# Order and queues of the first loads, a buffer of its own for the last mixer tile, y of tiles 11 to 15 on another queue, wider final stores

### What does this kernel compute?

```python
h = concat([meta_tokens, x])                       # (272, 2048)
hn = rms_norm(h, norm_mix)
u = (hn @ w_in).reshape(272, 128, 16)              # 128 groups of 16 channels
# each group: a diagonal complex recurrence with 64 states, input matrix b, output matrix c
x_t = abar * x_(t-1) + bbar @ u_t
y_t = real(c @ x_t) + d_skip * u_t
z = gelu(y)
vg = z @ w_glu                                     # (272, 4096)
h = h + vg[:, :2048] * sigmoid(vg[:, 2048:])
hn = rms_norm(h, norm_ffn)
# router: best of 4 groups, then the best 2 of its 8 experts, weights gates[t, e]
for e in range(32):
    hid = silu(hn @ w_gate[e]) * (hn @ w_up[e])    # 512 wide
    out += gates[:, e] * (hid @ w_down[e])
h = h + out
return rms_norm(h, norm_final)[16:]
```

### Which lines change?

The first loads all go over SP: meta tokens, x in two transfers of 128 rows and not eight of 32, the first unit of w_in, b, c, the second unit of w_in. The two waits ahead of w_in go. The T matrix of tile 15 gets a buffer of its own (`t_last`), and its fetch no longer waits for the y product of tile 13. y of tiles 11 to 15 is written and read on SP, each tile by a DRAM buffer of its own, placed in SP's order behind the k and u traffic of the same iteration. The final stores are four of 128 rows by half a row.

```diff
@@ -60,6 +60,7 @@
 UNIT = 4096
 EPS = 1e-6
 ROUND = 12582912.0
+Y_SP = 11
 TWO_PI = 6.2831845
 INV_2PI = 1.0 / (2.0 * math.pi)
 EXP_FLOOR = -32.0
@@ -146,6 +147,7 @@
         small = [y_sb[i // 8].rearrange("p g c -> p (g c)")[:, NS * (i % 4):NS * (i % 4) + NS] if i % 8 < 4
                  else s5b(NS) for i in range(16)]
         gain_rows = s5b(P)
+        t_last = s5b(GT, P)
         rs_u = s5b(T)
 
         nat = carver(REG3, CONST)
@@ -265,7 +267,7 @@
 
 
         u_dram = [nc.dram_tensor(f"u_dram{i}", (P, T), F32).ap() for i in range(2)]
-        y_dram = [nc.dram_tensor(f"y_dram{i}", (P, N), F32).ap() for i in range(2)]
+        y_dram = [nc.dram_tensor(f"y_dram{i}", (P, N), F32).ap() for i in range(2 + KT - Y_SP)]
         k_dram = [nc.dram_tensor(f"k_dram{i}", (H, GT, L * H), F32).ap() for i in range(2)]
         x_steps = a["x"].rearrange("b (c s) d -> (b s) c d", s=L)
         w_in = a["s5_w_in"].rearrange("a (k p) (n w) -> p (a n) k w", p=P, w=256)
@@ -296,6 +298,9 @@
         def flat(v):
             return v.rearrange("p g c -> p (g c)")
 
+        def t_of(m, j):
+            return t_last if isinstance(m, int) and m == KT - 1 else t_sb[j % 2]
+
         def z_of(m):
             return zT[:, bass.ds(m, 1), :].rearrange("p a t -> p (a t)")
 
@@ -316,14 +321,15 @@
 
         @block.sync
         def _(sp):
-            for s in range(L):
-                t, r0 = s // 4, (s % 4) * CR
-                sp.dma_start(h_nat[r0:r0 + CR, t, :], x_steps[s]).then_inc(s_h[t], 16)
             sp.dma_start(h_nat[0:META, 2, :], a["meta_tokens"]).then_inc(s_h[2], 16)
-            sp.wait_ge(s_par, 16 * 2)
-            sp.wait_ge(s_cpar, 16 * 2)
-            for n in range(2):
-                sp.dma_start(in_slot(n), w_in[:, n]).then_inc(ring[n], 16)
+            for t in range(2):
+                sp.dma_start(h_nat[:, t, :], x_steps[4 * t:4 * t + 4]).then_inc(s_h[t], 16)
+            sp.dma_start(in_slot(0), w_in[:, 0]).then_inc(ring[0], 16)
+            sp.dma_start(b_raw[:, 1], a["s5_b_im"].rearrange("a g n h -> (a g) n h")).then_inc(s_par, 16)
+            sp.dma_start(b_raw[:, 0], a["s5_b_re"].rearrange("a g n h -> (a g) n h")).then_inc(s_par, 16)
+            sp.dma_start(c_nat[:, :, 0, :], a["s5_c_re"].rearrange("a g h n -> (a g) h n")).then_inc(s_cpar, 16)
+            sp.dma_start(c_nat[:, :, 1, :], a["s5_c_im"].rearrange("a g h n -> (a g) h n")).then_inc(s_cpar, 16)
+            sp.dma_start(in_slot(1), w_in[:, 1]).then_inc(ring[1], 16)
 
 
             def u_send(m, j):
@@ -341,19 +347,19 @@
                                  u_dram[j % 2].rearrange("(g h) (s c) -> s h g c", g=GT, s=L)[s]
                                  ).then_inc(s_uch, 16)
 
-            def y_send(m, j, done):
+            def y_send(m, j):
 
 
                 sp.wait_ge(s_yev, m + 1)
-                need(sp, s_ych, (m - 1) * (16 * GT))
-                sp.dma_start(y_dram[j % 2], flat(y_sb[j % 2])).then_inc(done, 16)
-
-            def y_fetch(m, j, done):
-
+                sp.dma_start(y_dram[2 + m - Y_SP], flat(y_sb[j % 2])).then_inc(s_ylout, 16)
+
+            def y_fetch(m, j):
+
+                sp.wait_ge(s_ylout, (m - Y_SP + 1) * 16)
                 for g in range(GT):
                     sp.dma_start(z_of(m)[H * g:H * g + H].rearrange("h (t c) -> h t c", t=L),
-                                 y_dram[j % 2].rearrange("(t h) (g c) -> g h t c", t=L, g=GT)[g]
-                                 ).then_inc(done, 16)
+                                 y_dram[2 + m - Y_SP].rearrange("(t h) (g c) -> g h t c", t=L, g=GT)[g]
+                                 ).then_inc(s_ylast, 16)
 
             def k_send(m, j):
 
@@ -381,13 +387,12 @@
                     k_send(m + 2, j + 2)
                 if m + 3 < KT:
                     u_fetch(m + 3, j + 3)
-
-            y_send(KT - 1, KT - 1, s_ylout)
-            sp.wait_ge(s_ylout, 16)
-            y_fetch(KT - 1, KT - 1, s_ylast)
-
-            sp.wait_ge(s_ych, (KT - 1) * (16 * GT))
-            sp.wait_ge(s_ylast, 16 * GT)
+                if m >= Y_SP:
+                    y_send(m, j)
+                    y_fetch(m, j)
+
+            sp.wait_ge(s_ych, Y_SP * (16 * GT))
+            sp.wait_ge(s_ylast, (KT - Y_SP) * (16 * GT))
             for i in range(2):
                 sp.dma_start(in_slot(2 + i), w_glu[:, 1 + 8 * i]).then_inc(ring[2 + i], 16)
 
@@ -448,13 +453,12 @@
                              ).then_inc(s_gf, 16)
 
             def store(also):
-                for s in range(L):
-                    t, r0 = s // 4, (s % 4) * CR
-                    sp.wait_ge(s_o, t + 1)
-                    if also:
-                        sp.wait_ge(s_oa, t + 1)
-                    sp.dma_start(out_steps[s], f_out[r0:r0 + CR, t, :]).then_inc(s_out, 16)
-                sp.wait_ge(s_out, 16 * L)
+                half = slice(0, D // 2), slice(D // 2, D)
+                for t in range(NT):
+                    for h, ready in ((0, s_oa if also else s_o), (1, s_o)):
+                        sp.wait_ge(ready, t + 1)
+                        sp.dma_start(out_steps[4 * t:4 * t + 4, :, half[h]], f_out[:, t, half[h]]).then_inc(s_out, 16)
+                sp.wait_ge(s_out, 16 * 2 * NT)
 
             expert_pass(0)
             sp.wait_ge(s_count, 1)
@@ -497,8 +501,6 @@
             pool.iota(iota, pattern=[[1, SL]], base=0, channel_multiplier=0,
                       allow_small_or_imprecise_dtypes=True).then_inc(s_const, 1)
 
-            pool.dma_start(c_nat[:, :, 0, :], a["s5_c_re"].rearrange("a g h n -> (a g) h n")).then_inc(s_cpar, 16)
-            pool.dma_start(c_nat[:, :, 1, :], a["s5_c_im"].rearrange("a g h n -> (a g) h n")).then_inc(s_cpar, 16)
             pool.wait_ge(s_cpar, 16 * 2)
             pool.tensor_scalar(c_nat[:, :, 2, :], c_nat[:, :, 0, :], -1.0, None, ALU.mult).then_inc(s_cneg, 1)
             pool.tensor_scalar(c_nat[:, :, 1, :], c_nat[:, :, 1, :], -1.0, None, ALU.mult).then_inc(s_cneg, 1)
@@ -515,15 +517,18 @@
             pool.wait_ge(s_bct, 16)
             for i in range(2):
                 pool.memset(t_sb[i], 0.0).then_inc(s_tz, 1)
+            pool.memset(t_last, 0.0).then_inc(s_tz, 1)
 
             def t_fetch(m, j):
 
-                pool.wait_ge(s_tz, 2)
+                pool.wait_ge(s_tz, 3)
                 need(pool, s_tin, m * (16 * L))
                 pool.wait_ge(s_kout, (m + 1) * (16 * 4))
-                need(pool, s_y, m - 1)
+                if m < KT - 1:
+                    need(pool, s_y, m - 1)
+                into = t_of(m, j)
                 for q in range(L):
-                    pool.dma_start(t_sb[j % 2][H * q:H * q + H, :, P - H * (q + 1):P],
+                    pool.dma_start(into[H * q:H * q + H, :, P - H * (q + 1):P],
                                    k_dram[j % 2][:, :, 0:H * (q + 1)]).then_inc(s_tin, 16)
 
             def y_send(m, j):
@@ -542,13 +547,10 @@
 
             for m in range(KT):
                 t_fetch(m, m)
-                if m >= 3:
+                if 3 <= m < Y_SP + 3:
                     y_fetch(m - 3, m - 3)
-                if m >= 2:
+                if 2 <= m < Y_SP + 2:
                     y_send(m - 2, m - 2)
-            y_fetch(KT - 3, KT - 3)
-            y_send(KT - 2, KT - 2)
-            y_fetch(KT - 2, KT - 2)
 
 
             def residuals(it):
@@ -578,8 +580,6 @@
             for i, name in enumerate(("norm_mix", "norm_ffn", "s5_d")):
                 act.dma_start(gain_rows[KT * i:KT * i + KT], a[name].rearrange("a (k p) -> (a k) p", p=P)
                               ).then_inc(s_gains, 16)
-            act.dma_start(b_raw[:, 0], a["s5_b_re"].rearrange("a g n h -> (a g) n h")).then_inc(s_par, 16)
-            act.dma_start(b_raw[:, 1], a["s5_b_im"].rearrange("a g n h -> (a g) n h")).then_inc(s_par, 16)
             act.dma_start(g_moe, a["norm_ffn"].rearrange("a (p k) -> p (a k)", p=P)).then_inc(s_gmoe, 16)
 
             act.wait_ge(s_ang, 1)
@@ -608,7 +608,10 @@
             def y_copy(m, j):
 
                 act.wait_ge(s_yt, m + 1)
-                need(act, s_yout, (m - 1) * 16)
+                if isinstance(m, int) and m - 2 >= Y_SP:
+                    act.wait_ge(s_ylout, (m - 1 - Y_SP) * 16)
+                else:
+                    need(act, s_yout, (m - 1) * 16)
                 act.activation(y_sb[j % 2].rearrange("p (i b) c -> p b i c", b=2),
                                bank[7][:, 2 * P:4 * P].rearrange("p (b i c) -> p b i c", b=2, i=4),
                                ACT.Copy).then_inc(s_yev, 1)
@@ -687,9 +690,9 @@
 
             def gelu(i):
 
-                act.wait_ge(s_ych, min(4 * i + 4, KT - 1) * (16 * GT))
-                if i == 3:
-                    act.wait_ge(s_ylast, 16 * GT)
+                act.wait_ge(s_ych, min(4 * i + 4, Y_SP) * (16 * GT))
+                if 4 * i + 4 > Y_SP:
+                    act.wait_ge(s_ylast, (4 * i + 4 - Y_SP) * (16 * GT))
```

(4 more changed lines are left out.)

### Where does the old version spend its time?

How to read it: one execution, slowest core, us unless ns; L and a number is a source line. 1 busy time by engine, 2 the same in 40 slices (tenths; PEclk the granted TensorE clock), 3 DMA queues, 4 the chain that set the end, 5 groups by cost and what they waited for, 6 DMA issues and landing times.

```text
span 1478.5 us, 20358 instructions
## 1 busy us (share of the span) xinstructions
PE 1399.5 (95%) x8089; PEld 850.5 (58%) x8089; DVE 429.7 (29%) x804; ACT 251.7 (17%) x567; POOL 160.5 (11%) x307
## 2 busy tenths in 40 slices
PE   4999999799999999999999999999999999999995
PEld 2788888588888844544544544445445444453442
DVE  5789998101010311211211211112112111121013
ACT  4545556200000100000000000000000000000013
POOL 2137776400000000000000000000000000000000
PEclk9999999799999999999999999999999999999998
DMA  8156666469345278999999999999999999999993
GB/s 234 21 136 167 158 166 176 135 196 387 115 133 208 114 303 343 424 424 428 425 425 428 423 429 425 426 429 425 426 429 423 429 426 424 429 424 424 414 424 106
DMA packets 120551, 476.07 MB, mean 322 GB/s; under 512 B 29600, under 2 KB 84736, under 8 KB 87072
## 3 DMA queue, kind: packets, MB, share of 16 engines
q1 hardware_dynamic: 93888, 447.38, 75.2%
q10 hardware_dynamic: 17472, 17.93, 4.0%
q0 software_dynamic: 9136, 10.03, 3.3%
HBM read 467.81 MB, written 7.47 MB: 321 GB/s over the span
## 4 chain that ended last, share of the span: by engine, by line
PE 59%; DMA 27%; DVE 7%; issue 3%; POOL 1%; ACT 1%; SPq 1%; DVEq 0%; POOLq 0%; ACTq 0%
DMA arena<-in_moe_w_down 25%; PE bank L1140 19%; PE bank L1166 14%; PE bank L1053 13%; PE bank L849 3%; PE bank L1096 2%; PE bank L1111 2%; DMA arena<-in_meta_tokens 1%; PE bank L1219 1%; PE bank L840 1%; DVE arena L1445 1%; DVE arena L1452 1%; DVE arena L1443 1%; PE bank L966 1%; DVE arena L1438 1%
## 5 line engine op out<-in xcount | busy, mean ns | idle before, releaser
L1140 PE MATMUL bank<-arena 128*64 128x512 f32 x2048 | 447.7, 595 | 4.6 <-issue 3.0
L1140 PEld LDWEIGHTS bank<-arena 128*64 128x64 f32 x2048 | 148.9, 137 | 288.2 <-issue 286.2
L1166 PE MATMUL bank<-arena 128*64 128x512 f32 x960 | 209.3, 594 | 17.2 <-DMA arena<-in_moe_w_down 17.1
L1670 DVE TENSOR_TENSOR arena<-arena,bank 128x512 f32<-128x512 f32 x120 | 82.6, 688 | 444.4 <-PE bank L1111 444.4
L1053 PE MATMUL bank<-arena 128*128 128x256 f32 x896 | 196.8, 380 | 0.0
L1053 PEld LDWEIGHTS bank<-arena 128*128 128x128 f32 x896 | 169.2, 190 | 22.4
L849 PE MATMUL bank<-arena 128*128 128x272 f32 x512 | 151.1, 420 | 3.2 <-issue 3.2
L1166 PEld LDWEIGHTS bank<-arena 128*64 128x64 f32 x960 | 70.3, 137 | 145.7 <-issue 145.4
L1096 PE MATMUL bank<-arena 128*128 128x128 f32 x1024 | 119.7, 275 | 0.0
L1096 PEld LDWEIGHTS bank<-arena 128*128 128x128 f32 x1024 | 116.9, 192 | 0.8 <-issue 0.8
L1111 PE MATMUL bank<-arena 128*128 128x256 f32 x480 | 115.9, 392 | 0.0
(11 more groups left out here) (198 smaller groups left out, 909.8 us busy)
## 6 DMA issues: line engine op xcount, KB each, us to landing
arena<-in_moe_w_gate SPq DMA_DIRECT2D x64, 2048.0 KB, 18.9
arena<-in_moe_w_up SPq DMA_DIRECT2D x64, 2048.0 KB, 23.4
arena<-in_moe_w_down SPq DMA_DIRECT2D x64, 2048.0 KB, 26.0
arena<-in_s_w_glu SPq DMA_DIRECT2D x14, 2048.0 KB, 13.1
arena<-in_s_w_in ACTq DMA_DIRECT2D x6, 2048.0 KB, 10.5
arena<-in_s_w_in SPq DMA_DIRECT2D x2, 2048.0 KB, 11.2
arena<-in_s_w_glu ACTq DMA_DIRECT2D x2, 2048.0 KB, 11.4
u_dram<-arena SPq DMA_DIRECT2D x16, 136.0 KB, 2.0
```

What stands on the lines that cost most here:

```text
L1140: last = pe.matmul(bank[j % 2][SL * i:SL * i + SL, :], xg[:, KT // 2 * half + k, SL * (j % 2):SL * (j % 2) + SL], gu_slot((2 * g + i) % 8) ...
L1166: last = pe.matmul(bank[4 + c % 2][SL * i:SL * i + SL, :], hid[i][:, f, :], dn_slot(u % 8)[:, f % 2, 512 * c:512 * c + 512], start=(f == 0 ...
L1670: dve.tensor_tensor(two_k, two_k, bank[6 + k % 2][:, :], ADD).then_inc(s_acc, 1)
```

### How fast was the old version?

| | |
|---|---|
| median of 3 runs | 1476.82 us (1476.8 to 1478.25) |
| the profiled execution | 1480.23 us, span 1478.5 us |
| mean granted clock of PE | 0.989 |
| PE busy | 1399.5 us (95%) |
| VectorE (DVE), ScalarE (ACT), GpSimd (POOL) busy | 429.7, 251.7, 160.5 us |
| moved by DMA | 476.07 MB, mean 322 GB/s |
| chain that ended last | PE 59%, DMA 27%, DVE 7%, issue 3% |

### What was predicted before the run?

It took the GLU from 285 us as matmul-bound, then experts alternating fixed matmul blocks and a sliding wait for down weights; front 6.5, mixer's end 3.5 and stores 2 make 12 us off 1476.8: 1464.8 us, range 1460 to 1471.

### What happened to the run time?

Slower: a run takes 2.4% more time than it did.

The change made the kernel slower: 1512.43 us, median of 4 runs (1507.74 to 1515.99), against 1477.13 us before (1476.8 to 1478.25) on the same chip. The ratio is 1.0236, 95% interval 1.0207 to 1.0264.

What follows compares the result with a forecast made beforehand.

Steps and rivals of the forecast that it cites:

- x in by about 10 us, w_in by 16: Front of the kernel: in the new order of loads x should be in by about 10 us and w_in by about 16.
- The four wider stores save 2 us: End of the kernel: eight store issues take 6.81 us; four wider ones, scalar halves first, should save 2 us.
- The order of the loads saves 6.5 us: Front: earlier x and w_in let the first product start near 29.6 us and not at 36.28, 6.5 us off.
- their 13.4 us: Front: the transposes take 13.4 us, paced by ScalarE, so they end near 27 us.
- The 3.23 us: Front: PE's wait until 36.28 us before the first product, taken as a wait for the first w_in unit.
- said to end at 28.44 and barely move: Front: VectorE's nat4 copies, which the first product also stands behind, end at 28.44 us and barely move.
- The mixer's end gives 3.5 us: Mixer's end: y on SP and T's own buffer end the last fetch some 4 us earlier; 3.5 us counted, cap 3.9.
- the last k would slip 5 to 6 us: Mixer's end: k's last send, behind y on SP, slips 5 to 6 us, about what the free GpSimd queue gives back.
- After 285 us nothing swallows a shift: GLU and experts: matmul-bound from 285 us, and the 30.37 us wait for down weights slides along, so no gain is swallowed.
- The strongest way to the other side: Case for slower: SP's queue makes T 8 us late, C's 256-byte pieces delay w_in 1 and stacks; 1480 us, chance 0.02.

### Why was the prediction wrong?

The forecast was 12 us faster, 1464.8 us; the kernel became 35 us slower. The main cause is the shape of the widened transfers of x and of the output. Their DRAM side has an outermost dimension of 4, and they ran on 4 of the 16 DMA engines: the share of engines busy stood at 0.25 once the other loads had drained (71 to 86 GB/s), and all through the stores (55 to 105 GB/s), with exactly four packets under way for about nine tenths of these stretches. x landed at 39.2 us, where all first loads had been in at 18.5 us, and the stores ended 27.0 us after the last vector steps began, where it had been 11.6. With x alone put back to eight transfers of 32 rows the kernel took 1489.11 us (one run), 23.3 less than the changed kernel; with the stores put back as well, 1474.87 us, another 14.2 less. Conversely the kernel before with only x widened took 1509.32 us (one run) against 1477.77. Halving the outermost dimension to 2, in transfers of half the size, gave a share of 0.13 and 1522.67 us (one run), so in these transfers the number of engines followed the outermost dimension and not the size. What was not tried is a transfer of 128 rows with another dimension outermost.

Point by point:

- *x in by about 10 us, w_in by 16.* This is the step that failed first. The two times were set without a row or a rate, and without asking how a 128-row transfer from a pattern of 4 by 32 rows is divided over the DMA engines. x took until 39.2 us. w_in landed 42.2 us after its issue at 2.68, although twelve engines stood idle from 24 to 36 us (share 0.26). Of its 2048 packets 1536 started before 20 us and the last 512, four sixteenths, from 36.9 us on; that fits four of sixteen equal shares standing behind x on x's four engines. Up to the last vector steps 20.4 us were lost.
- *The four wider stores save 2 us.* Wrong in the same way: the issues were counted, eight against four, and 15.3 us were lost. Fewer issues were hardly a gain either: four took SP 7.52 us here and 6.13 with x back in eight transfers, eight had taken 6.81.
- *The order of the loads saves 6.5 us, the first product moving from 36.28 to 29.6.* The mechanism was right for x in eight transfers, except for this wait, and the size was not. The transposes kept their 13.4 us: ScalarE makes two copies for each of their sixteen blocks, and a pair took 0.83 us, 13.3 in all. Put in alone, with x in eight transfers, the new order gave 4.5 us (2.8 to 6.1), the transposes starting at 14.0 and the first product at 32.4. The 3.23 us that PE had waited before the first product had been put down to w_in, and removed from the sum. The wait was there again, 4.0 us, with w_in landed at 19.9 us; even in the kernel before its first unit had landed near 31 us, before that wait began at 33.05. It belongs to VectorE: after PE's four transposes of the mixer's parameters it copies them, reduces, does one product of 1024 columns and then the two steps on the meta columns, which end at 36.2 us in the trace of before, and the first product starts at 36.28. The term left out is those 3.2 us, 4.0 in the new order. A smaller miss went the other way: the copies that these four transposes wait for were said to end at 28.44 and barely move, but ended at 22.85, 5.6 us sooner, so that the wait began at 28.40 and not at 29.6.
- *The mixer's end gives 3.5 us.* With this part of the change alone the gain was 1.4 us (0.1 to 2.8). The forecast saw that the last k would slip 5 to 6 us (5.9 measured) and held that the free GpSimd queue would give it back. It gave back 2.4: the product on T of tile 15 started 3.6 us later, at 269.83 and not at 266.25, and PE stood idle 11.3 us before it instead of 5.2. Against that stood the 3.88 us stall before the GELU, now gone, and the slow matmuls that had followed it (32 in 10.19 us, 0.32 each; without the stall 0.22 each, so 3.1 us less), which the forecast hadn't counted. Taken together, with x and the stores in eight transfers each, the order of the loads and the mixer's part gave 2.9 us (1.9 to 5.5), where the forecast had 10; that this is less than 4.5 and 1.4 added up is not clear of the spread.
- *After 285 us nothing swallows a shift.* This held in most runs, in both directions: 20.1 us later at the first full GLU tile (315.75 against 295.66) was 20.4 us later at the last vector steps, and of the 6.3 us that the kernel with both transfers put back was ahead at that tile (289.33) 6.4 were left at those steps. It did not hold in the kernel with the new order of the loads alone: 6.2 us ahead at that tile, it was 4.3 ahead at those steps. Its granted clock stood at 0.50 from 495.0 to 498.4 us, where the kernel before had 1.00, which is 1.7 of the lost 1.9 us, by an estimate from half the clock for 3.4 us.
- *The strongest way to the other side* was told as a late T and C loads in small pieces, 1480 us. T did come late, by 3.6 us and not by 8, but the transfers that decided were others; the 256-byte pieces of C (4096 of them, under way from 43.0 to 50.7 us) cost nothing that the chain shows.

### What carries over to other kernels?

Before merging transfers, look at the outermost dimension of the DRAM side, not at the number of partitions or bytes alone. In this kernel 4 there went with four busy engines, 2 with two and 32 with nearly all sixteen (share 0.94): 128 rows gathered as 4 by 32 were worse than four transfers of 32, by 23 us at the start of this kernel, and the half-row stores of the same shape by 14 us at its end. In a profile, look for stretches where the share of busy DMA engines stands at a plain fraction (0.25, 0.13) while something waits for a transfer. And a wait marked as "issue" has to be traced to the semaphores in the code before it is entered in a sum as one transfer's.

### What did the runs show of the hardware?

- The issue of a transfer can hold the queue for long. After the change SP spent 35.99 us in the issue of b_im, the fourth large transfer in its order, and was let go when x had landed; with x in eight transfers the same issue took 8.33 us, and there too it ended as x landed (13.79 and 13.84 us). In both runs, then, the issue of a later transfer was held until x, ahead of it in the queue, had landed. A wait in SP's queue held back what stood behind it too: w_in, behind the waits for b and c, was issued at 22.61 us in the kernel before, as the second part of c landed, and at 35.05 us with x alone in two wide transfers, as the imaginary part of b landed.
- A stall of 3.88 us in PE before the GELU of the last tiles was followed by 10 us at a mean granted clock of 0.70, between 0.50 and 1.00, the only two levels in the traces of this case. Where PE's idle time lay before the last T instead (the kernel with only the mixer's part of the change), the clock stood at 0.50 during it (258 to 269 us) and at 0.99 from 274 us. So the stall had cost about 3 us more than itself.
- The price of that stall was not the same in every run. With only the order of the loads changed the stall was 3.29 us, the clock stood at 0.50 for 3.4 us from 280.0 and not for 6.8 (284.2 to 291.0 in the kernel before), and the 32 matmuls took 8.82 us and not 10.19. But the clock stood at 0.50 again from 495.0 to 498.4 us, after PE had been busy 3.80 us of the 5 before. The kernel before with x in two and in four wider transfers had such a second stretch too, at 528 and at 542 us. Why it comes there stays open.
- Four engines moved 105 GB/s in the later part of the wide stores and two moved 53 GB/s of x, about 26 GB/s each; all sixteen moved 426 GB/s over the experts' stretch (700 to 1400 us, share 1.01), 26.6 each. In the first part of the wide stores four engines, as busy by their share, moved only 60 GB/s, and from 24 to 36 us four moved 71 to 86 GB/s of x. What held them back there wasn't tried. By an estimate from the 105 GB/s, the 2.10 MB of the stores would have taken 20.0 us and not the 25.7 from the first issue to the end, so the slower part is at most 5.7 us of their loss.
